# Value projection as whole fp32 products, and the order of the work behind it, in an eight-core hybrid mixer block

### What is the reference?

```python
z = jnp.einsum('bnd,de->bne', h, w_in)            # v_raw is 1024 of its columns, 4 heads x 256
...
y_a = _rmsnorm(h_a, head_g)                       # per head, over 256 columns
y_a = y_a * jax.nn.sigmoid(o_raw)
merged = jax.nn.sigmoid(ga_raw) * jnp.einsum('bne,ed->bnd', y_a, w_pa) + sigmoid(gb_raw) * (y_b @ w_pb)
out = jnp.einsum('bnd,de->bne', merged, w_out)
x = x + g1 * out
x = x + g2 * _swiglu(_modulate(_rmsnorm(x, norm2_g), sh2, sc2), w_ff1, w_ff3, w_ff2)
```

### Which lines change?

The `wv` units join those multiplied whole in fp32: T itself is the stationary side and the raw unit the moving side, one product in the place of three. A_hi, A_lo and their casts and subtractions are gone, as are the eight splits of `wv`. The 16 KB that A_hi held open as four more raw places already for `wv` 0 to 3 (once `pb` 7 is used and P is made); the last two raw places, which lie over T, open for `pa` 2 and 3 once `wv` 7 is used. ScalarE and VectorE take the `pa` splits up earlier: `pa` 0 and 1 ahead of head 0, `pa` 4 and 5 ahead of head 1, and on ScalarE `pa` 2 and 3 between the roots of heads 2 and 3. The split of the lower half of the transposed rows stands right behind head 1 on both engines. TensorE's order is unchanged.

```diff
--- before.py
+++ after.py
@@ -125,14 +125,14 @@
 
 def ring_places():
 
-    first_late, first_more = AT[("xn", PH_ORDER[0])], AT[("pa", BY_ROWS[6])]
+    first_late, first_wv, first_more = AT[("xn", PH_ORDER[0])], AT[("wv", 0)], AT[("pa", BY_ROWS[4])]
     places, had, last = {}, [0] * (NRAW + NMORE), [0] * (NRAW + NMORE)
-    opens, ring, mid = set(), 0, 0
+    opens, ring, mid = {}, 0, 0
     for n, un in enumerate(SEQ):
-        if n in (first_late, first_more):
-            order = sorted(range(NRAW), key=lambda slot: last[slot])
-            if n == first_more:
-                order = list(range(NRAW, NRAW + NMORE)) + order
+        if n in (first_late, first_wv, first_more):
+            order = sorted(range({first_late: NRAW, first_wv: NRAW, first_more: NRAW + 4}[n]), key=lambda slot: last[slot])
+            if n > first_late:
+                order = ([NRAW, NRAW + 1, NRAW + 2, NRAW + 3] if n == first_wv else [NRAW + 4, NRAW + 5]) + order
             ring = 0
         if un in EARLY:
             slot = EARLY[un]
@@ -144,8 +144,10 @@
         else:
             slot = order[ring % len(order)]
             ring += 1
-        if n >= first_more and n - first_more < NMORE:
-            opens.add(un)
+        if first_wv <= n < first_wv + 4:
+            opens[un] = ("pb", 7)
+        if first_more <= n < first_more + 2:
+            opens[un] = ("wv", 7)
         places[un], last[slot] = (slot, had[slot]), n
         had[slot] += 1
     return places, opens
@@ -153,7 +155,7 @@
 
 PLACE, OPENS = ring_places()
 
-WHOLE = ("wq", "vb", "u", "gb", "ga", "pb")
+WHOLE = ("wq", "vb", "u", "gb", "ga", "pb", "wv")
 SPLITS = [u for u in SEQ if u[0] not in ("ada", "sc", "sh") and u[0] not in WHOLE and not u[0].startswith("xt")]
 SPLIT = {u: n for n, u in enumerate(SPLITS)}
 SHARED = [u for u in SEQ if u[0] != "xn" and not u[0].startswith("xt")]
@@ -299,8 +301,6 @@
     vbg = sb_at("vbg", [P, D], c0 + 23680)
     u = sb_at("u", [P, D], c0 + 28672)
     so = sb_at("so", [P, D], c0 + 32768)
-    A_hi = sb_at("A_hi", [P, KT, HALF], c0, F32R)
-    A_lo = sb_at("A_lo", [P, KT, HALF], c0 + 16384, F32R)
     T = sb_at("T", [P, KT, HALF], c0 + 16384)
 
     raw += [sb_at("raw%d" % (NRAW + i), [P, UNIT], c0 + i * UNIT * 4) for i in range(NMORE)]
...
@@ -474,7 +474,8 @@
                     sp.wait_ge(s["S_done"], NCH)
                 if un in OPENS:
 
-                    sp.wait_ge(s["used"], after(("wv", 7)))
+                    sp.wait_ge(*taken(OPENS[un]))
+                    sp.wait_ge(s["P_made"], NCH)
                 if un[0] == "xn":
                     src = xnat[un[1]]
                 elif un[0].startswith("xt"):
@@ -911,14 +912,14 @@
                         pe.wait_ge(s["ya_made"], 2)
                         transposed_half(ya, 0, 2, s["yaT_done"])
                     un = ("wv", 2 * h + ui)
-                    pe.wait_ge(*taken(un))
+                    pe.wait_ge(*arrived(un))
                     for kk in range(4):
                         k = 4 * ui + kk
                         if h == 0:
-                            pe.wait_ge(s["A_lo_made"], k + 1)
-                        i = three(dst, [x[:, k, h * P:(h + 1) * P] for x in (A_hi, A_lo)],
-                                  [x[:, kk * DV:(kk + 1) * DV] for x in parts(un)], k, k == 0, k == KT - 1)
-                    i.then_inc(s["used"], 1)
+                            pe.wait_ge(s["A_made"], k + 1)
+                        i = mm(dst, T[:, k, h * P:(h + 1) * P], raw_of(un)[:, kk * DV:(kk + 1) * DV],
+                               start=(k == 0), stop=(k == KT - 1))
+                    i.then_inc(made[PLACE[un][0]], 1)
 
             def project_rows(kind, rows, half, bank, act):
 
@@ -1245,22 +1246,14 @@
             high(("xn", 2))
             for c in range(MIX_FIRST, LC):
                 high(("xn", c))
-            high_of("wv", 0, 2)
-            for d in range(KT):
-                if d == KT - 1:
-                    high(("wv", 2))
-                act.wait_ge(s["A_made"], d + 1)
-                nc.scalar.copy(A_hi[:, d, :], T[:, d, :]).then_inc(s["A_hi_made"], 1)
             def gate_out(n, dst, bank):
                 act.wait_ge(s["gB_done"], n + 1)
                 for half in range(2):
                     nc.scalar.copy(dst[:, half * HALF:(half + 1) * HALF], B[bank + half][:, :]).then_inc(s["gB_out"], 1)
 
-            high_of("wv", 3, 3)
-
             def head_root(h):
 
-                act.wait_ge(s["used"], after(("wv", 2 * h + 1)))
+                act.wait_ge(*taken(("wv", 2 * h + 1)))
                 if h:
                     act.wait_ge(s["y_sq"], h)
                 go(junk_a[:, 0:DV], B[4 + h][:, 0:DV], ACT.Square,
@@ -1268,20 +1261,19 @@
                 act.wait_ge(s["y_sq"], h + 1)
                 go(ys[:, 1, h:h + 1], ys[:, 0, h:h + 1], ACT.Sqrt, bias=one_eps[:, 1:2], scale=1.0 / DV).then_inc(s["yr_sqrt"], 1)
 
+            high_rows("pa", 0)
             head_root(0)
-            high_of("wv", 6, 2)
+            high_rows("pa", 1)
             head_root(1)
-            high_rows("pa", 0)
-            head_root(2)
 
             def split_half(done, half, bank, dst, made_sem):
                 act.wait_ge(done, half + 1)
                 nc.scalar.copy(dst[:, 4 * half:4 * half + 4, :].rearrange("p k t -> p (k t)"), B[bank][:, :]).then_inc(made_sem, 1)
 
             split_half(s["yaT_done"], 0, 2, yT_hi, s["yaT_hi"])
-            high_rows("pa", 1)
+            head_root(2)
+            high_rows("pa", 2)
             head_root(3)
-            high_rows("pa", 2)
             split_half(s["yaT_done"], 1, 3, yT_hi, s["yaT_hi"])
             high_rows("pa", 3)
             high_rows("out", 0)
@@ -1826,11 +1818,6 @@
                 v.tensor_tensor(dgr[n][:, :, :], ident.unsqueeze(1).to_broadcast([P, KT, P]),
                                 gcol[:, n, :].unsqueeze(2).to_broadcast([P, KT, P]), ALU.mult).then_inc(s["dgr_made"], 1)
 
-            def mixed_low(d):
-                dve.wait_ge(s["A_hi_made"], d + 1)
-                v.tensor_sub(A_lo[:, d, :], T[:, d, :], A_hi[:, d, :].bitcast(F32)).then_inc(s["A_lo_made"], 1)
-
-            low_of("wv", 0, 2)
             for d in range(KT):
                 if d < KT - 1:
                     dve.wait_ge(s["ph_done"], KT + d)
@@ -1838,10 +1825,7 @@
                     dve.wait_ge(s["used"], after(("xn", PH_ORDER[-1])))
                 v.scalar_tensor_tensor(T[:, d, :], B[d][:, :], a1[:, 0, d:d + 1], T[:, d, :], ALU.mult, ALU.add)\
                     .then_inc(s["A_made"], 1)
-                if d:
-                    mixed_low(d - 1)
-            mixed_low(KT - 1)
-            low_of("wv", 2, 4)
+            low_rows("pa", 0)
             dve.wait_ge(s["gain_in"], 32)
 
             def head_rows(h):
@@ -1854,12 +1838,10 @@
                 v.tensor_mul(ya[:, at], ya[:, at], so[:, at]).then_inc(s["ya_made"], 1)
 
             head_rows(0)
-            low_of("wv", 6, 2)
+            low_rows("pa", 1)
             head_rows(1)
-            low_rows("pa", 0)
+            split_low(s["yaT_hi"], 0, 2, yT_hi, yT_lo, s["yaT_made"])
             head_rows(2)
-            split_low(s["yaT_hi"], 0, 2, yT_hi, yT_lo, s["yaT_made"])
-            low_rows("pa", 1)
             head_rows(3)
             low_rows("pa", 2)
             split_low(s["yaT_hi"], 1, 3, yT_hi, yT_lo, s["yaT_made"])
```

More of the change, by code:

```diff
@@ L387, in build_program @@
         P_ready gelu_vb gelu_u vss vr_arg vr_sqrt vbn_made sv_done yb_made ybT_done ybT_made
-        gb_sig gb_used ga_sig o_sig ph_done T_made A_made A_hi_made A_lo_made den_made parts_made rows_done rows_out_of
+        gb_sig gb_used ga_sig o_sig ph_done T_made A_made den_made parts_made rows_done rows_out_of
         U_made W_done bt_done T_set
```

### What did one profiled run look like?

One profiled execution on the slowest core, in us unless ns is written; L12 is line 12 of the kernel. 1 busy time (PEld: TensorE's weight loads), 2 busy tenths in 40 slices (PEclk: granted clock), 3 DMA queues, 4 the chain that ended last, 5 costly groups with the idle time before them and its releaser, 6 DMA issues.

```text
span 466.3 us, 6906 instructions; the slowest of 8 cores (460.6 to 466.3 us)
## 1 busy us (share of the span) xinstructions
PE 432.7 (93%) x2058; PEld 324.9 (70%) x2058; DVE 346.8 (74%) x605; ACT 243.4 (52%) x356; POOL 0.2 (0%) x4
## 2 busy tenths in 40 slices
PE   5699799999999999999999999879968999999992
PEld 2578489989544444977358888777647888888871
DVE  1356639898788985677768759997867878888784
ACT  2455452355407472764461113775746777666762
POOL 0000000000000000000000000000000000000000
PEclk9999799899899988889999999988998888888897
DMA  6999768724999999986951879399998999999601
GB/s 173 331 332 305 202 218 241 220 85 140 320 337 271 328 276 283 319 277 181 318 178 41 254 249 283 120 261 312 336 302 290 315 328 336 327 325 333 237 1 45
DMA packets 33302, 116.90 MB, mean 251 GB/s; under 512 B 3953, under 2 KB 4209, under 8 KB 33266
## 3 DMA queue, kind: packets, MB, share of 16 engines
q1 hardware_dynamic: 33266, 116.47, 78.7%
HBM read 115.93 MB, written 0.52 MB: 250 GB/s over the span
## 4 chain that ended last, share of the span: by engine, by line
PE 79%; DVE 9%; issue 5%; ACT 4%; DMA 2%; DVEq 0%; ACTq 0%; SPq 0%
PE bank L511 49%; PE bank L533 17%; PE bank L745 2%; DVE wlo L1352 2%; DVE xa_lo L1395 2%; DMA wg_t<-wg 2%; PE bank L682 2%; ACT xa_hi L1068 1%; PE bank L551 1%; DVE acc L1416 1%; ACT whi L1030 1%; PE bank L801 1%; PE bank L572 1%; PE bank L766 1%; PE bank L612 1%
## 5 line engine op out<-in xcount | busy, mean ns | idle before, releaser
L1352 DVE TENSOR_TENSOR wlo<-raw,whi 128x1024 fp32r<-128x1024 f32 x106 | 128.2, 1223 | 32.5 <-ACT whi L1030 31.0
L1030 ACT CAST whi<-raw 128x1024 fp32r<-128x1024 f32 x106 | 110.2, 1050 | 73.8 <-PE bank L511 64.1
L511 PE MATMUL bank<-xa_hi,whi 128*128 128x396 f32 (+2 forms) x128 | 43.4, 339 | 1.5 <-DVE gT L1436 1.0
L511 PE MATMUL bank<-whi,h2T_hi 128*128 128x512 f32 x88 | 38.3, 436 | 3.3 <-DVE h2T_lo L1911 3.3
L511 PE MATMUL bank<-xa_lo,whi 128*128 128x396 f32 (+2 forms) x128 | 41.3, 323 | 0.0
L511 PE MATMUL bank<-xa_hi,wlo 128*128 128x396 f32 (+2 forms) x128 | 41.2, 322 | 0.0
L511 PE MATMUL bank<-wlo,h2T_hi 128*128 128x512 f32 x88 | 37.9, 431 | 0.0
L511 PE MATMUL bank<-whi,h2T_lo 128*128 128x512 f32 x88 | 37.9, 430 | 0.0
L533 PE MATMUL bank<-raw,hown 128*128 128x512 f32 x72 | 35.2, 646 | 0.0
L511 PE MATMUL bank<-P_hi,whi 128*128 128x512 f32 x80 | 31.9, 399 | 0.0
L511 PE MATMUL bank<-P_hi,wlo 128*128 128x512 f32 x80 | 31.5, 394 | 0.0
(11 more groups left out here) (339 smaller groups left out, 811.0 us busy)
## 6 DMA issues: line engine op xcount, KB each, us to landing
raw<-wts SPq DMA_DIRECT2D x153, 512.0 KB, 7.1
mid<-wts SPq DMA_DIRECT2D x29, 512.0 KB, 9.8
early<-wts SPq DMA_DIRECT2D x12, 512.0 KB, 8.1
raw<-xnat SPq DMA_DIRECT2D x10, 512.0 KB, 8.3
raw<-xtc SPq DMA_DIRECT2D x6, 396.0 KB, 10.1
gain<-gains SPq DMA_DIRECT2D x3, 512.0 KB, 10.4
raw<-xtc SPq DMA_DIRECT2D x4, 264.0 KB, 5.6
raw<-xtc SPq DMA_DIRECT2D x2, 512.0 KB, 5.5
```

The source lines that it names most:

```text
L511: i = mm(dst, lhs[a], rhs[b], start=(first and step == 0), stop=(last and step == 2))
L1030: nc.scalar.copy(whi[n % NSPLIT][:, :], raw_of(un)[:, :]).then_inc(s["hi_made"], 1)
L1352: v.tensor_sub(lo[:, :], raw_of(un)[:, :], hi[:, :].bitcast(F32)).then_inc(made[PLACE[un][0]], 1)
```

### How fast was the old version?

| what | value |
|---|---|
| measured time, median of 2 runs | 469.04 us (468.0 to 470.08) |
| profiled execution's own time | 467.8 us |
| its span, slowest core (core 4) | 466.3 us |
| spans of the 8 cores | 460.6 to 466.3 us |
| busy: PE, VectorE, ScalarE | 432.7, 346.8, 243.4 us |
| VectorE `wlo` of a unit (L1352) | 106 times, 1223 ns each |
| ScalarE `whi` of a unit (L1030) | 106 times, 1050 ns each |
| DMA of a unit into a raw place | 153 times, 512 KB, 7.1 us from issue to landing (median) |

### What was expected?

Splits of `wv` on ScalarE and VectorE, not TensorE, were taken to pace the stretch. First `pa` some 5 us earlier, part given back, about 2 to 3 us staying; 469.0 less 3.5 gave 465.5 us, 461.5 to 469.0 in 8 of 10.

### Faster or slower?

The edit cost 1.5% of the run time.

The changed kernel takes 475.31 us (median of 11 runs, 472.7 to 477.19) against 468.47 us for the kernel before (10 runs). The ratio, 1.0149 with a 95% interval of 1.0119 to 1.0178, is of the fast runs alone, those in which neither die was held back at a lower clock. That is some 7 us slower, where 3.5 us less was forecast. The profiled execution took 475.7 us; its slowest core, core 6, has a span of 474.2 us at a mean granted clock of 0.910, against 466.3 us on core 4 at 0.906 before.

A forecast was written before the change was run, and what follows sets the result against it.

The forecast's parts named there:

- TensorE's wait on the splits of `wv`: Value projection to first `pa` product: ScalarE and VectorE splits, 1.05 and 1.22 us a unit, pace 16.9 us; removed.
- the strongest way to the other side: Head 3's root waiting on late `pa` 2 and 3 takes all gain, clock falls when idle: near 471 us; no own chance.
- The rates of the feed-forward: Feed-forward: TensorE busy at granted clock 0.81, DMA at 326 GB/s, neither changes, so the gain carries to the end.
- the price of a whole fp32 product: Value products: eight plain fp32 products of 256 columns took 2.10 us, so four heads take about 8.4 us.
- The rows of the first two heads: Heads 0 and 1: roots and `ya` rows, with four `pa` splits between, finish only near 305.
- the landing of `pa` 2 and 3: Loads may start when `wv` 7 is used; with landing and two casts, head 3's root comes near 313.
- the clock behind the wait: Idle stretch before the second transposes: clock falls only in the adverse case, like twelve products at 4.58 against 2.77 us.
- a head start of four units: DMA, nearly idle in 294 to 301 (share 0.04), fetches four `pa` units earlier.

### Why was the prediction wrong?

**The main cause.** The kernel became slower because ScalarE casts the units `pa` 2 and 3 ahead of the root of head 3, while the loads of these two units may start only when the last value product has been made: their places lie over T, the stationary side of those products. TensorE stood idle for 8.7 us on the slowest core, 314.0 to 322.7, waiting for head 3's rows (4.9 to 8.7 us over the eight cores). With that root put ahead of the two casts this wait was gone, and the second transposes came 17.3 to 17.6 us after the first value product in the place of 23.7 to 27.4, with 1.9 to 4.7 us of waiting left at the products of `pa` 2. With the order kept and the two units loaded into earlier places, 3.4 us of the wait stayed, as their casts also need the split pairs of `pa` 0 and 1. Each of the two moves by itself brought the feed-forward about 4 us forward; with both TensorE had no such wait at all and the feed-forward started 51.1 to 52.5 us after the first value product in the place of 59.1 to 63.8. Of that difference some 1.3 us is the clock during the value products (13.38 us for 56 of their records on the slowest core of the changed kernel, 12.09 us at the full clock). That the lost time lies in this stretch is shown by the traces; a total time under that of the kernel before was not shown.

**What was right.** That TensorE's wait on the splits of `wv` would go: the first `pa` product did come earlier, at 311.1 in the place of 312.4. That head 3's root would wait behind late casts was named both in the sum and as the strongest way to the other side, though the price there, an end near 471 us, was short as well. The rates of the feed-forward, clock 0.81 and some 330 GB/s, stayed. From the first feed-forward product to the end it took 115.0 us against 115.3.

**The step that failed first: the price of a whole fp32 product.** The prediction took the row of eight records in 2.10 us for eight products. They were four: the source makes four products there, one a group, the profile books a whole fp32 product as two records, and the 32 value products stand in the trace as 64. They took 15.1 us and not 8.4, and at the full clock 0.43 us each (12.09 us for 28), where one fp32r product of the same shape started every 0.117 us. So one whole product costs TensorE more than the three of the split, 0.35 us. The Trainium skill, "FP8 and Floating Point Precision", section "TensorE Precision Notes", says that true fp32 takes four passes through the array; the trace agrees, 0.43 against 0.117 us. So the value products ended at 311.1 and not near 306.5, and since the late loads wait for that end, everything behind it moved by 4.6 us.

**The rows of the first two heads, behind that price.** The price is not all of the 4.6 us. With half of the products left out, and the other two repairs in, the products took TensorE about 8.1 us, near the 8.4 us of the forecast. Still the last value product ended 13.2 to 14.0 us after the first and not the 11.0 that the forecast had (295.5 to 306.5). The rows of the first two heads were done 10.3 to 11.1 us after the first product and not 9.5 (near 305), TensorE stood idle for 4.2 to 5.0 us ahead of them, and behind that wait the granted clock was 0.50 to 0.52. So the forecast had also put the rows of the two heads too early and the clock behind a wait at nothing; the dear products hid both. In that run the feed-forward came at best 0.9 us earlier than with the repairs alone.

**The step that failed next: the landing of `pa` 2 and 3.** The prediction let head 3's root come about 6.5 us after the last value product, near 313, with both casts inside that time. It came at 320.4, 9.3 us after: on that core the first load of a queue that had stood idle, `pa` 2, landed 6.8 us after its issue, and the next, `pa` 3, whose cast also stands ahead of the root, 7.6 us after its own. The step failed on half of the cores. On cores 1, 2, 4 and 7 `pa` 2 landed in 3.1 to 3.4 us and the root came 5.7 to 6.0 us after the last value product, close to the forecast; on cores 0, 3, 5 and 6 it landed in 5.2 to 6.8 us and the root came 8.1 to 9.3 us after, and the slowest core sets the time. On the slowest core both misses add up: 4.6 us from the end of the products and some 3 us from the landing make about the 7.6 us between the forecast end of head 3's rows (near 315) and the measured one (322.6). The second transposes started at 322.8, where they started at 317.0 in the kernel before: 5.8 us late.

**What the sum left out: the clock behind the wait.** The idle stretch was put only into the unlikely case. After it the granted clock was 0.52 (322.7 to 329.0), near the lower of its two levels, 1.2 GHz: twelve products of 512 columns started every 0.43 us and not 0.23. The kernel before has such a slow dozen too (4.58 us), but ahead of the second transposes, where the changed kernel ran at the full clock. From the second transposes to the feed-forward it took 36.4 us against 34.1, which is the other 2.4 us of the 8.2 by which the feed-forward started late in the two traces; the transposes and the 36 `pa` products behind them alone took 11.7 us against 9.2. The Trainium skill, "TensorE: Matmul & The Clock Gate", section "What's actually happening", says that the throttled state is the default and activity releases it; the trace agrees, 1.00 ahead of the 8.7 us of idle time and 0.52 behind it.

**DMA.** The prediction counted a head start of four units as help; its stretch gave 2 to 3 us and its sum took off 3.5, with no row for the rest. The kernel had that head start, and then the queue stood still: a share of 0.10 in 301 to 312, since a unit that must wait for T stood next in the one queue and held all that came behind it.

### What carries over to other kernels?

When places are opened late, follow the first unit that uses them to the engine that casts it, and look at what stands behind that cast in the same program: an in-order engine makes everything behind it wait for the load. Put work whose input is complete ahead of casts whose unit is not yet on its way, and give late places to the units that are needed last. Before a row is used as a price, count its records against the loops of the source.

### What did the runs show that was not expected?

Taking TensorE's value products from 13.8 us to about 8.1 moved the first `pa` product by no more than 1.1 us, because the rows of heads 0 and 1, behind two loads, two casts and two roots, come only 10.3 to 11.1 us after the first product, and behind TensorE's wait for them the granted clock was 0.50 to 0.52. And one load, that of `pa` 2, which every core of the changed kernel issues 0.1 us after its last value product, took 3.1 to 3.4 us on four cores of one trace and 5.2 to 6.8 us on the other four. Of each pair of neighbours (0 and 1, 2 and 3, 4 and 5, 6 and 7) one core had the short landing and one the long. In the 8 us behind the last value product DMA moved 300 to 312 GB/s on the four with the short landing and 196 to 209 GB/s on the others. Whether the two of a pair take this rate from each other no run separates, so the reason stays open.
